# A hybrid decoder layer: all sixteen gate tiles through the seven-product scheme, branch rows as filler of the last attention head, maps combined one step later

### What is the reference?

```python
proj = u @ w_in
gq, gk, gv, gr, ga, dq, dk, dv, gates = jnp.split(proj, split_points(IN_SIZES), axis=-1)
ya = gla(gq, gk, gv, ga, gla_alpha_w2, gla_alpha_b)
ya = rmsnorm(ya, gla_head_norm) * jax.nn.silu(gr).reshape(B, S, GLA_HEADS, GLA_DV)
ya = ya.reshape(B, S, GLA_VW) @ w_branch_a            # 512 -> 1024
yb = diff_attention(dq, dk, dv, ...)                   # 4 heads, causal, two maps a head
yb = rmsnorm(yb, diff_head_norm) * (1.0 - lam_init)
yb = yb.reshape(B, S, DIFF_VW) @ w_branch_b            # 512 -> 1024
g_a, g_b = jnp.split(jax.nn.sigmoid(gates), N_BRANCH, axis=-1)   # 2 x 1024 columns
return (g_a * ya + g_b * yb) @ w_out
```

### What does the change do?

All 16 gate tiles go through the seven-product scheme (eight pairs in place of six); the four direct projections and their sigmoids are gone. In the last head, steps 2 to 7 are filled with the first three rows of branch a (12 matmuls a half row). Its input, the finished linear-attention output, is split into high and low parts for that: ScalarE makes the high parts of one token half in step 1 and of the other in step 2, GpSimd the low parts. ScalarE copies the rows out of PSUM, GpSimd multiplies them with the gates. The 13 rows left run behind the head with three pairs of banks in place of two. On VectorE, in all heads, the map of block i+1 is combined at step i before the maxima of block i+2; before, the map of block i+2 was combined right behind its maxima.

```diff
-EARLY = 3
+FILLED = 3
-GATES = [(0, m) for m in range(EARLY + 1, KT)] + [(1, m) for m in range(KT)]
+GATES = [(br, m) for br in range(2) for m in range(KT)]
...
         def fill_of(hd, i):
             if hd == DIFF_H - 1 and i >= 2:
-                return "gate", i % 2
+                return "branch", i % 2
...
+        def row_bank(br, m):
+            return (4, 6, 0)[(KT * br + m - FILLED) % 3]
... GpSimd
-            straight(U_HEAD + SLOTS, MIX_UNITS - U_HEAD - SLOTS)
+            def low_ya(hf):
+                for j in range(4):
+                    pool.wait_ge(yhi_ready, 4 * hf + j + 1)
+                    nc.gpsimd.tensor_tensor(y_part(0, 1, j, hf), ya[:, j, half(hf)], y_part(0, 0, j, hf).bitcast(F32),
+                                            ALU.subtract).then_inc(ylo_ready, 1)
+            def gate_row(m):
+                gate_here(pool, GATES.index((0, m)))
+                for hf in range(2):
+                    pool.wait_ge(row_kept, 2 * m + hf + 1)
+                    nc.gpsimd.tensor_tensor(z[m][:, half(hf)], z[m][:, half(hf)], staged[m][:, half(hf)],
+                                            ALU.mult).then_inc(row_gated, 1)
+            first = BRANCH_UNIT[0, 0]
+            straight(U_HEAD + SLOTS, first + 2 - U_HEAD - SLOTS)
+            low_ya(0)
+            low_ya(1)
+            split_unit(first + 2)
+            gate_row(0)
+            gate_row(1)
+            split_unit(first + 3)
+            gate_row(2)
+            straight(first + 4, MIX_UNITS - first - 4)
... ScalarE
+                def high_ya(hf):
+                    act.wait_ge(rt_ready, 2 * (DIFF_H - 1) + hf + 1)
+                    for j in range(4):
+                        copy(y_part(0, 0, j, hf), ya[:, j, half(hf)], yhi_ready)
...
                         if hd + i > 0:
                             squares_b(*((hd, i - 1) if i > 0 else (hd - 1, TT - 1)))
...
+                        if hd == DIFF_H - 1 and i in (1, 2):
+                            high_ya(i - 1)
                         if i != 6:
                             fill_out(hd, i)
... VectorE
+                        following = (hd, i + 1) if i + 1 < TT else (hd + 1, 0)
+                        if following[0] < DIFF_H:
+                            combine(*following)
                         if ahead[0] < DIFF_H:
                             maxima(*ahead)
...
-                        if ahead[0] < DIFF_H:
-                            combine(*ahead)
... TensorE
+                def filled(i):
+                    m, hf = filled_row(i), i % 2
+                    if i == 2:
+                        pe.wait_ge(r_ready, 2 * DIFF_H)
+                    else:
+                        pe.wait_ge(row_kept, i - 2)
+                    u = BRANCH_UNIT[0, m // 2]
+                    if m % 2 + hf == 0:
+                        pe.wait_ge(w_split, MB + u + 1)
+                    for k in range(4):
+                        if m == 0:
+                            pe.wait_ge(ylo_ready, 4 * hf + k + 1)
+                        mm = row_three(0, m, k, hf, ps[0])
...
-                branch_product(0, 0)
-                pe.wait_ge(gate_kept, 2 * EARLY)
...
-                u = BRANCH_UNIT["gate", 0, EARLY]
-                project(MB + u, u % SLOTS, 2 + 4 * (EARLY % 2)).then_inc(unit_done, 1)
                 for br in range(2):
-                    for m in range(0 if br else 2, KT):
+                    for m in range(0 if br else FILLED, KT):
                         branch_product(br, m)
```

More of the change, by code:

```diff
@@ L50 @@
 U_HEAD, U_BRANCH = 9, 25
-U_OUT = U_BRANCH + 12
+U_OUT = U_BRANCH + KT
 MIX_UNITS = U_OUT + KT
-EARLY = 3
-_order = [("gate", 0, m) for m in range(EARLY)] + [("w", 0, 0), ("gate", 0, 3), ("w", 0, 1)]
-_order += [("w", _br, _i) for _br in range(2) for _i in range(0 if _br else 2, 4)]
-BRANCH_UNIT = {what: U_BRANCH + n for n, what in enumerate(_order)}
+FILLED = 3
+BRANCH_UNIT = {(br, i): U_BRANCH + 4 * br + i for br in range(2) for i in range(4)}
 MB = 0
-GATES = [(0, m) for m in range(EARLY + 1, KT)] + [(1, m) for m in range(KT)]
+GATES = [(br, m) for br in range(2) for m in range(KT)]
 GATE_TILES = len(GATES) // 2
@@ L109, in build_program @@
         col_sums, fold = small[:, 4:36], small[:, 36:68]
-        with ExitStack() as st_:
-            y_parts = st_.enter_context(nc.sbuf_tensor("y_parts", [P, 4, S], F32R))
         h = sb("h", [P, KT, S])
@@ L274, in build_program, with y_part @@
         ratio = sm("ratio", [P, 2])
[L276 to L283, removed]
+        def y_part(br, part, j, hf=None):
+            if br == 0:
+                return u_hi[:, hf, 4 * part + j, :]
+            row = ((0, 1, 4, 6), (2, 3, 5, 7))[part][j]
+            if hf is None:
+                return rar[:, row * S:(row + 1) * S]
+            return rar[:, row * S + hf * HALF:row * S + (hf + 1) * HALF]
         z = [far[:, j * S:(j + 1) * S] for j in (6, 7, 5, 8, 0, 1, 2, 3)]
@@ L288, in build_program @@
         staged = [u_lo[:, j // 4, 2 * (j % 4):2 * (j % 4) + 2, :].rearrange("p a b -> p (a b)").bitcast(F32) for j in range(8)]
-        staged += [staged[j] for j in (0, 1, 7, 3)]
+        STAGED_AGAIN = (0, 1, 2, 4, 5, 6, 7, 3)
+        staged += [staged[j] for j in STAGED_AGAIN]
         gate_dram = nc.dram_tensor("gate_dram", (len(GATES), P, S), F32).ap()
@@ L435, in build_program @@
         ylo_ready = sem("ylo_ready")
-        sig_ready = sem("sig_ready")
         zz_ready = sem("zz_ready")
+        row_kept = sem("row_kept")
+        row_gated = sem("row_gated")
         zhi_ready = sem("zhi_ready")
@@ L501, in fill_of, with filled_row @@
             if hd == DIFF_H - 1 and i >= 2:
-                return "gate", i % 2
+                return "branch", i % 2
             return FILL[i]
+        def filled_row(i):
+            return i // 2 - 1
         def r_unit(hd):
@@ L508, in completes @@
         def completes(hd, i):
-            return i in ((1, 6, 7) if hd < DIFF_H - 1 else (1, 3, 5, 7))
+            return i in ((1, 6, 7) if hd < DIFF_H - 1 else (1, 5))
         def fill_count(hd, i):
@@ L519, in unit_count @@
                 return MB + r_unit(hd) + {1: 1, 6: 2, 7: 4}[i]
-            return MB + r_unit(hd) + (i + 1) // 2
+            return MB + r_unit(hd) + {1: 1, 5: 2}[i]
         FIRST = [("k", 0), ("k", 1), ("q", 0), ("q", 1)]
@@ L535, in q_scale, with row_count, zz_count, row_consumed @@
             return 4.0 ** hd
+        def row_bank(br, m):
+            return (4, 6, 0)[(KT * br + m - FILLED) % 3]
+        def row_count(br, m):
+            return (KT * br + m) // 2 + 1 - (FILLED + 1) // 2
+        def zz_count(br, m, hf):
+            return 2 * (KT * br + m - FILLED) + hf + 1
+        def row_consumed(engine, br, m):
+            if br == 0 and m < FILLED:
+                engine.wait_ge(row_gated, 2 * m + 2)
+            else:
+                engine.wait_ge(zz_ready, zz_count(br, m, 1))
         X_BANK = (0, 1, 4, 5)
@@ L779, in raw_loads, with mix_place, mix_slot @@
             return f * (ffn_loads(r % SLOTS) + MIX_LOADS) + r // SLOTS + 1
+        def mix_place(u):
+            return u if u < U_GV else u + len(GATES)
+        def mix_slot(u):
+            return mix_place(u) % SLOTS
         def mix_loads(u):
-            return ffn_loads(u % SLOTS) + u // SLOTS + 1 + (len(GATES) // SLOTS if u >= U_GV else 0)
+            return ffn_loads(mix_slot(u)) + mix_place(u) // SLOTS + 1
         def gate_slot(j):
@@ L895, in columns @@
                     sp.wait_ge(w_split, u - SLOTS + 1)
-                sp.dma_start(w_raw[:, u % SLOTS, :].rearrange("p (k m) -> p k m", k=KT),
-                             w[:, c].rearrange("(k p) m -> p k m", p=P)).then_inc(w_in_sem[u % SLOTS], 16)
+                slot = mix_slot(u)
+                sp.dma_start(w_raw[:, slot, :].rearrange("p (k m) -> p k m", k=KT),
+                             w[:, c].rearrange("(k p) m -> p k m", p=P)).then_inc(w_in_sem[slot], 16)
             def ffn_columns(f, slot, c, freed):
@@ L1059, in gate_back @@
                 if i >= 8:
-                    br, m = GATES[(0, 1, 7, 3)[i - 8]]
-                    sp.wait_ge(zz_ready, 2 * KT * br + 2 * m + 2)
+                    row_consumed(sp, 0, STAGED_AGAIN[i - 8])
                 sp.dma_start(staged[i], gate_dram[i]).then_inc(s_, 16)
@@ L1088, in _ @@
                     sp.dma_start(h_dram, h[:].rearrange("p k s -> p (k s)")).then_inc(spill, 16)
[L1089 to L1100, removed]
+            for (br, i), u in BRANCH_UNIT.items():
+                wb = (a["w_branch_a"][0], a["w_branch_b"][0])[br]
+                slot = mix_slot(u)
+                sp.wait_ge(w_split, u - SLOTS + 1)
+                sp.dma_start(w_raw[:, slot, :].rearrange("p (k m) -> p k m", k=4),
+                             wb[:, 2 * P * i:2 * P * (i + 1)].rearrange("(k p) m -> p k m", p=P)
+                             ).then_inc(w_in_sem[slot], 16)
+                if (br, i) == (1, 0):
@@ L1101, in _ @@
```

(137 more changed lines are left out.)

11 lines of the change are left out of this document (4 added, 7 removed).

### What did one profiled run look like?

How to read it: one execution, slowest core, us unless ns; L and a number is a source line. 1 busy time by engine, 2 the same in 40 slices (tenths; PEclk the granted TensorE clock), 3 DMA queues, 4 the chain that set the end, 5 groups by cost and what they waited for, 6 DMA issues and landing times.

```text
span 2141.5 us, 28194 instructions
## 1 busy us (share of the span) xinstructions
PE 2106.8 (98%) x10225; PEld 1733.8 (81%) x10225; DVE 1354.6 (63%) x2077; ACT 841.9 (39%) x1571; POOL 1349.1 (63%) x1072
## 2 busy tenths in 40 slices
PE   8999999999999999999999999999999999999998
PEld 7788778778878788888788888888788888888887
DVE  6867777778956921288666663534766444459956
ACT  7432223234445433345444452114423332234444
POOL 6688878878964677543322132336688877769943
PEclk9999999999999999999999999999999999999999
DMA  7245555558333333300111013411243333366333
GB/s 286 86 142 170 177 163 162 182 189 296 90 100 112 119 99 109 88 11 2 40 40 30 21 40 122 165 49 49 84 151 97 111 101 118 104 225 202 94 99 123
DMA packets 228618, 248.86 MB, mean 116 GB/s; under 512 B 10479, under 2 KB 155010, under 8 KB 228226
## 3 DMA queue, kind: packets, MB, share of 16 engines
q1 hardware_dynamic: 228338, 246.81, 35.7%
q10 hardware_dynamic: 144, 0.26, 0.0%
HBM read 191.98 MB, written 55.05 MB: 115 GB/s over the span
## 4 chain that ended last, share of the span: by engine, by line
PE 77%; DVE 13%; DMA 4%; issue 3%; ACT 2%; SPq 1%; POOL 0%; DVEq 0%; ACTq 0%; POOLq 0%
PE ps L2883 27%; PE ps L3038 16%; PE ps L2758 15%; PE ps L2894 6%; PE ps L2839 5%; DMA ada_half<-in_w_ada 3%; PE ps L3290 2%; PE ps L3255 1%; DVE x_op L2248 1%; DVE ada_acc L2058 1%; DMA ada_full<-in_w_ada 1%; DMA q<-in_ffn_w_out 1%; PE ps L3171 1%; PE ps L3275 1%; PE ps L3104 1%
## 5 line engine op out<-in xcount | busy, mean ns | idle before, releaser
L1213 POOL TENSOR_TENSOR w_lo<-w_raw,w_hi 128x512 fp32r<-128x512 f32 x240 | 352.2, 1478 | 91.5 <-ACT w_hi L1506 90.7
L2883 PE MATMUL ps<-t,w_hi 128*128 128x512 f32 x1280 | 396.9, 391 | 7.0 <-POOL w_lo L1213 3.4
L3038 PE MATMUL ps<-x_op,w_hi 128*128 128x512 f32 x1208 | 373.5, 390 | 4.3 <-DVE x_op L2248 3.0
L1506 ACT ACTIVATE w_hi<-w_raw 128x512 fp32r<-128x512 f32 x240 | 143.3, 624 | 381.1 <-POOL w_raw L1278 168.5
L2883 PEld LDWEIGHTS ps<-t,w_hi 128*128 128x128 f32 x1280 | 240.0, 188 | 61.3 <-DVE bufs L2271 7.0
L3038 PEld LDWEIGHTS ps<-x_op,w_hi 128*128 128x128 f32 x1208 | 226.1, 188 | 54.9 <-POOL w_lo L1213 5.7
L1213 POOL TENSOR_TENSOR w_lo<-q,w_hi 128x512 fp32r<-128x512 f32 x132 | 198.2, 1511 | 102.2 <-ACT w_hi L1506 102.2
L2883 PE MATMUL ps<-t,w_lo 128*128 128x512 f32 x640 | 249.5, 390 | 0.0
L1180 POOL TENSOR_SCALAR w_hi<-w_raw 128x1024 fp32r<-128x1024 f32 x41 | 44.4, 1084 | 323.0 <-PE ps L2758 267.8
L3038 PE MATMUL ps<-x_op,w_lo 128*128 128x512 f32 x604 | 235.1, 389 | 0.0
L2248 DVE TENSOR_TENSOR x_op<-x_raw,x_op 128x512 fp32r<-128x512 f32 x154 | 177.8, 1164 | 83.8 <-ACT x_op L1516 82.7
(11 more groups left out here) (402 smaller groups left out, 4408.0 us busy)
## 6 DMA issues: line engine op xcount, KB each, us to landing
w_raw<-in_ffn_w_in SPq DMA_DIRECT2D x88, 512.0 KB, 4.0
hid_dram<-hid_raw SPq DMA_DIRECT2D x154, 256.0 KB, 5.1
x_raw<-hid_dram SPq DMA_DIRECT2D x154, 256.0 KB, 2.6
ada_half<-in_w_ada SPq DMA_DIRECT2D x112, 256.0 KB, 2.7
w_raw<-in_w_in SPq DMA_DIRECT2D x41, 512.0 KB, 3.7
q<-in_ffn_w_out SPq DMA_DIRECT2D x6, 1536.0 KB, 9.1
ada_full<-in_w_ada SPq DMA_DIRECT2D x16, 512.0 KB, 12.3
gate_dram<-h SPq DMA_DIRECT2D x12, 512.0 KB
```

Source lines behind the costliest of these rows:

```text
L1213: nc.gpsimd.tensor_tensor(lo, src, hi.bitcast(F32), ALU.subtract).then_inc(hs_ready, 1)
L1506: nc.scalar.activation(hs_place(n)[0], src, ACT.Copy).then_inc(wa_high, 1)
L2883: mm = nc.tensor.matmul(ps[bank][:], w[i], x[:, k, :], start=(first and k == 0 and q == 0), stop=(k == 3 and q == 2), skip_group_check=True)
L3038: mm = nc.tensor.matmul(ps[down_bank(p) + m][:], w[:, tile(m)], x_op[:, n % 3, x, :], start=(p in (0, 1, 3) and k == 0 and q == 0), stop=( ...
```

### What were the times without the change?

| what | value |
|---|---|
| median of three runs | 2144.24 us (2140.76 to 2148.03) |
| profiled execution, its own time | 2143.3 us |
| its span in the profile | 2141.5 us |
| mean granted TensorE clock | 0.996 |
| TensorE busy | 2106.8 us, 98% of the span |
| TensorE weight loads | 1733.8 us, 81% |
| VectorE busy | 1354.6 us, 63% |
| GpSimd busy | 1349.1 us, 63% |
| ScalarE busy | 841.9 us, 39% |
| chain that ended last, by engine | TensorE 77%, VectorE 13%, DMA 4%, issue 3% |

### Faster or slower?

Run time went up by 1.6%.

The changed kernel takes 2177.99 us (median of five runs, 2176.18 to 2185.62) against 2144.24 us, which is a median of five runs as well. The ratio is 1.0162, 95% interval 1.014 to 1.0184: 33.7 us slower. The profiled execution took 2176.8 us, with a span of 2175.0 us and a mean granted clock of 0.992.

What follows compares the result with a forecast made beforehand. The prediction took TensorE to bound the kernel through the attention heads and branch products. It set 12 us of last-head idle time against 5.4 us saved, about 7 us slower, and predicted 2150.5 us, between 2140 and 2160.

Steps and rivals of the forecast that it cites:

- 7 us slower from the last head alone: Last head: 12 us of idle time less 5.4 us of saved TensorE work, about 7 us slower, 2151 us.
- saves VectorE its wait for the exponentials but not this: Steps 4 to 7, last head: combining later spares VectorE's wait, not the 1 to 2 us each next fill is held back.
- TensorE's matmuls follow one another without a wait: Attention heads and branch products: TensorE bounds the kernel, its matmuls running without a wait.
- 12 us of idle time: Last head, steps 2 to 7: TensorE idle time once the fills shrink from 5.5 to 2.7 us, put at 12 us.
- the sum: Whole kernel: 12 us idle time minus 5.4 us of TensorE work saved, about 7 us slower.
- 5.4 for the 24 matmuls saved: Gate tiles: 192 direct matmuls removed, 168 in two seven-product pairs added, 24 less, 5.4 us of TensorE.
- 8 us of it in steps 2 and 3: Last head: late copies and the late split of the other token half cost about 8 us.
- 4 for steps 4 to 7: Last head: VectorE's work, about 6.5 us a step, and the row's copy hold back each next fill 1 to 2 us.
- 0.227 was counted: Last head's fills: 0.227 us a matmul, from 24 matmuls between 1249.0 and 1254.5 us in the kernel before.
- The high parts were expected there: Last head: four ScalarE copies for the other token half, only behind step 2's exponentials, which end near 1258.
- the fill of step 3 was said to wait for GpSimd's low parts: Last head: four GpSimd subtractions of 1.48 us put the last low part near 1265; step 3's fill used to end at 1262.6.
- The strongest way to the other side: Last head: softmax keeps up, waits stay within a few microseconds, the 24 matmuls saved show in full, 2139 us.

### Why was the prediction wrong: the order on VectorE was taken to be free?

**The main cause.** The prediction forecast 7 us slower from the last head alone and said of the later combine only that it "saves VectorE its wait for the exponentials but not this" ("this" being the time for which VectorE's work and the copy hold back the next short fill). That sentence is the step that failed: it counted VectorE's own wait, put the order's cost at nothing, and did not ask who stands behind the combine. With VectorE's old order put back alone, the changed kernel took 2155.6 us, 12.1 us over before in place of 33.7; the new order alone in the kernel before cost 22.3 us. So the order is some 22 us of the 33.7. It acts in every head, 7.2 us each in heads 1 and 2; the prediction took over for these heads that TensorE's matmuls follow one another without a wait, and with the new order they no longer do.

It costs in two places. The first is step 6 of a head. There VectorE makes the low part of the next head's queries, which waits for the end of that step's fill, and the combine of block 7 now stands behind it; before, that map had been combined one step earlier. The timeline of the kernel after shows it in head 1, in turn VectorE (low part, ratio, combine), ScalarE (copy of the fill), TensorE (values of step 6, transposes of step 7) and GpSimd:

```profile
1198.72 0.69 DVE L2396 SCALAR_TENSOR_TENSOR rar<-ps,rar 128x512 fp32r<-128x512 f32 x1 [2.90 <-ACT rar L1672]
...
1199.52 1.14 DVE L2569 SCALAR_TENSOR_TENSOR ratio<-lsum,rec,lams 128x1 f32<-128x1 f32 x1
1200.69 2.25 DVE L2573 SCALAR_TENSOR_TENSOR h<-h,ratio 128x1024 f32<-128x1024 f32 x1
...
1198.09 0.60 ACT L1672 ACTIVATE rar<-ps 128x512 fp32r<-128x512 f32 x1 [3.93 <-PE ps L2780]
...
1198.53 1.94 PE L3312 MATMUL ps<-rar 128*128 128x256 f32 x14
1202.99 1.86 PE L3297 MATMUL ps<-ident,h 128*128 128x128 f32 x8 [2.52 <-DVE h L2573]
...
1198.22 1.05 POOL L1207 TENSOR_SCALAR w_hi<-w_raw 128x1024 fp32r<-128x1024 f32 x1 [41.02 <-PE ps L2780]
1199.35 2.51 POOL L1213 TENSOR_TENSOR w_lo<-w_raw,w_hi 128x512 fp32r<-128x512 f32 x2
```

VectorE sits idle 2.90 us, then combines while TensorE waits 2.52 us; the eight transposes then take 1.86 us against 1.04 in the same place before, at the lower of TensorE's two clock levels (granted clock 0.56 from 1202.9 to 1204.8 us). The end of the fill also lets GpSimd split the next weights, so that the late combine runs beside it and takes 2.25 us. Before, the map of block 7 was done ahead of GpSimd's work, in 1.28 us (rows of head 2: VectorE, GpSimd, and TensorE's transposes):

```profile
1213.97 0.22 DVE L2542 SCALAR_TENSOR_TENSOR ratio<-lsum,rec,lams 128x1 f32<-128x1 f32 x1
1214.22 1.28 DVE L2546 SCALAR_TENSOR_TENSOR h<-h,ratio 128x1024 f32<-128x1024 f32 x1
...
1220.90 1.05 POOL L1180 TENSOR_SCALAR w_hi<-w_raw 128x1024 fp32r<-128x1024 f32 x1 [37.91 <-PE ps L2758]
1222.03 2.52 POOL L1186 TENSOR_TENSOR w_lo<-w_raw,w_hi 128x512 fp32r<-128x512 f32 x2
...
1223.00 1.04 PE L3275 MATMUL ps<-ident,h 128*128 128x128 f32 x8
```

The Trainium skill, "GPSIMD Engine Reference", section Specifications, says that GpSimd shares its memory interfaces with VectorE and contends with VectorE instructions that have two SBUF inputs, as this combine has. The rows agree, 2.25 beside GpSimd's work against 1.28 us without; no run here isolates it.

With only that combine moved ahead of the low part, heads 1 and 2 went from 75.0 to 70.8 and 70.7 us, heads 0 to 2 together from 225.1 to 213.8, and the kernel to 2168.1 us.

The second place is the copy of the fill. The chain is: combine of block i+1, maxima of block i+2, exponentials, copy, next fill. ScalarE copies a fill out of its single PSUM bank behind the exponentials, and these follow the maxima. Before, at step 3 of head 2, the copy ended at 1188.28, about 0.9 us ahead of the next fill. After, the fill at the same place waits 1.46 us for it (two rows of before, one of after):

```profile
1187.71 0.57 ACT L1620 ACTIVATE far<-ps 128x512 f32<-128x512 f32 x1
1189.15 0.50 PE L2758 MATMUL ps<-u_hi,w_hi 128*128 128x512 f32 x1
...
1240.85 0.50 PE L2780 MATMUL ps<-u_hi,w_hi 128*128 128x512 f32 x1 [1.46 <-ACT far L1672]
```

So the copy comes 2.3 us later than it did, seen from TensorE. The combine with the two small instructions ahead of it takes 1.1 us of that (1234.86 to 1235.97). By the other 1.2 us the copy of the fill before, a silu, was late already: the same chain, one step earlier. With the maxima put ahead of the combine the fills' waits went out of head 2, heads 0 to 2 together fell from 225.1 to 219.2 us, and the kernel took 2167.2 us. The two repairs, one at a time, took 11.3 and 5.9 us off heads 0 to 2, together 17.2 of the 19.2 that the order costs there; no run has both.

**The last head.** Right in mechanism, too small in size. It was said that the short fills give TensorE nothing to do while the split of branch a's input, the softmax and the copies go on: 12 us of idle time. With VectorE's old order put back, the head takes 67.9 us, where 66.4 less 16.3 would be 50.1: 17.8 us come back. Of these 11.3 are idle time, close to the 12 forecast. The other 6.5 are TensorE's own work: it is busy for 56.6 us where 50.1 were counted, with the granted clock at 0.90 in place of 1.00. That term, work that runs slower once TensorE waits, the sum did not have. With it the sum comes out, for the kernel with the old order: 11.3 + 6.5 - 5.4 for the 24 matmuls saved is 12.4 us, and 12.1 were measured. That the idle time was met is in part luck: the sum had 8 us of it in steps 2 and 3 and left 4 for steps 4 to 7, and the waits in that run add up to 5.5 and 5.8.

With the split left out as well, the kernel went from 2155.6 to 2151.0 us and the head from 67.9 to 61.3, 3.8 us of that idle time. With the fills done twice, 16.3 us of matmuls more, the head was only 3.3 us longer (and the kernel 2160.5 us), which shows that their length is not what sets it. In the changed kernel itself the head lost 21.7 us (71.8 less 50.1), 13.2 of them idle and 8.5 of longer TensorE work, at a granted clock of 0.88. The fills of steps 2 and 3 there, each after a wait:

```profile
1304.55 1.31 PE L3277 MATMUL ps<-rar 64*128 64x512 f32 x12
1308.33 0.73 PE L2780 MATMUL ps<-u_hi,w_hi 128*128 128x512 f32 x2 [2.47 <-ACT far L1852]
...
1309.27 1.05 PE L2780 MATMUL ps<-u_hi,w_hi 128*128 128x512 f32 x2
1310.12 0.63 PE L2780 MATMUL ps<-u_hi,w_lo 128*128 128x512 f32 x1
...
1312.78 0.88 PE L3312 MATMUL ps<-rar 128*128 128x256 f32 x6
...
1320.01 1.22 PE L2780 MATMUL ps<-u_hi,w_hi 128*128 128x512 f32 x2 [4.20 <-ACT far L1672]
1321.03 0.63 PE L2780 MATMUL ps<-u_hi,w_lo 128*128 128x512 f32 x1
1321.45 1.05 PE L2780 MATMUL ps<-u_hi,w_hi 128*128 128x512 f32 x2
1322.31 0.63 PE L2780 MATMUL ps<-u_hi,w_lo 128*128 128x512 f32 x1
1322.73 1.05 PE L2780 MATMUL ps<-u_hi,w_hi 128*128 128x512 f32 x2
```

The three matmuls from 1321.45 to 1322.73 start 0.427 us apart, at a granted clock of 0.50 (1320.0 to 1325.3 us), which is the level of 1.2 GHz; 0.227 was counted. So the fill of step 3 took 5.3 us in place of 2.7. The Trainium skill, "TensorE: Matmul & The Clock Gate", section "Wait — 56ns, not 53.3ns?", gives 426.7 ns from start to start for 512 columns at the lower clock: these rows agree.

And ScalarE's side of the same steps: the silu that the fill of step 2 waits for, then in step 3 the exponentials, the four high parts of the split, and only then the copy that the fill waits for.

```profile
1307.68 0.60 ACT L1852 ACTIVATE far<-ps 128x512 f32<-128x512 f32 x1
...
1315.37 0.83 ACT L1889 ACTIVATE h<-h,nmx 128x640 f32<-128x640 f32 x1 [4.80 <-DVE nmx L2560]
...
1317.30 2.17 ACT L1672 ACTIVATE u_hi<-far 128x512 fp32r<-128x512 f32 x4
1319.38 0.57 ACT L1672 ACTIVATE far<-ps 128x512 f32<-128x512 f32 x1
```

The high parts were expected there. But the fill of step 3 was said to wait for GpSimd's low parts, and what it waited for is that copy, of the fill before, in ScalarE's queue behind the high parts: it ended at 1319.95 and the fill began at 1320.01.

**The gates.** Right in the count, 24 matmuls less; the 5.4 us for them are that count at the pace of before, and no run isolates them. The two added pairs show as 37.4 us up to the first scores (a stretch that differs by up to 7 us between kernels alike), and what was taken out behind the heads as 28.5 us, both near the count of matmuls (38.1 and 27.2).

**The strongest way to the other side**, that the softmax keeps up with the shorter steps, did not come: even with VectorE's old order put back TensorE was idle for 11.3 us of the last head.

### What carries over to other kernels?

Before an instruction is moved ahead of another in an engine's queue, follow what stands behind it through every engine: here a combine that TensorE had never had to wait for was put ahead of maxima on which the exponentials, a copy behind them in ScalarE's queue, and TensorE's next fill depended, with 0.9 us to spare. Look also for the one step in a loop where the queue holds a wait on the busiest engine; a piece of work moved behind that wait falls onto the path.

Filler hides a latency only while it is as long as that latency. Here, with the old order, fills shorter by 16.3 us and the added split left the last head 1.5 us longer (67.9 against 66.4); without the split it was 5.1 us shorter, not 16.3. Price such a stage by the chain that the filler hid, with TensorE's work in it at the clock that it gets once it waits, and the moved work as added elsewhere.

### What did the runs show of the hardware?

A wait of a few microseconds on TensorE can cost more than its length. In the last head of the changed kernel the waits of 2.47 and 4.20 us were each followed by matmuls of 512 columns at 0.427 us, and the granted clock of that head was 0.88; with fills twice as long and VectorE's old order it was 0.98. Behind waits of 1.45 and 1.46 us in heads 1 and 2 the matmuls stayed 0.23 us apart.

A combine of 128x1024 took 2.25 us while GpSimd subtracted and 1.28 us while it was idle, and the 128x1 ratio ahead of it 1.14 against 0.22 us. The ends say more than the lengths. GpSimd's two subtractions lasted to 1200.64 and 1201.86 us; the ratio, a single column, ended at 1200.66 and the combine at 1202.94, 1.08 us behind the second. In the kernel before, a ratio beside GpSimd's subtractions took 1.05 us (from 1236.68 to 1237.73) and these ended at 1237.72. Where VectorE's instruction came just ahead of GpSimd's (1179.84 and 1179.94), it kept its 0.75 us and the two subtractions took 3.06 in place of 2.5 us. That reads as one engine held until the other's instruction is done, rather than both slowed throughout; no run isolates it.
